# Product of probabilities and v in bank 2's upper half, attention's part of a step ahead of the chunk states, in an encoder layer on eight cores

### Which function is being tuned?

```python
D_MODEL, SEQ = 1024, 1024           # SSD: 32 heads of 64, 4 groups, state 128, chunks of 128
                                    # attention: 16 heads of 64, 4 kv heads, window 128
h = rmsnorm(x, pre_mix_norm)
z, xBC, dtf_raw, dtb_raw, q, k, v, gate_a, gate_b = split(h @ w_in)
xs, Bm, Cm = split(silu(depthwise_conv(xBC, conv_w, conv_b)))       # 5 taps
dt_f, dt_b = softplus(dtf_raw + dt_bias_f), softplus(dtb_raw + dt_bias_b)

# one direction of the scan, by chunks
CB = einsum('bclgn,bcsgn->bcgls', Cc, Bc)
y_diag = einsum('bcgls,bcgrls,bcsgrp->bclgrp', CB, decay_in, xdt)
states = einsum('bcsgn,bcsgr,bcsgrp->bcgrpn', Bc, decay_to_end, xdt)
y_off = einsum('bclgn,bcgrpn,bclgr->bclgrp', Cc, states_in, exp(a_cum))
# y = y_diag + y_off of both directions, + D_skip * xs
y_ssd = rmsnorm(y * silu(z), ssd_norm) @ w_ssd_proj

# attention, 4 query heads (r) to each of 4 kv heads (k)
scores = einsum('bnqkrd,bnskd->bnkrqs', qb, kwin) * D ** -0.5 + bias   # ALiBi, window mask
p = exp(scores - m)                                                    # m: maximum, with the sink
out = einsum('bnkrqs,bnskd->bnqkrd', p, vwin) / (sum(p) + exp(sink - m))
y_attn = out @ w_attn_proj

mix = (sigmoid(gate_a) * y_ssd + sigmoid(gate_b) * y_attn) @ w_out
x = x + rmsnorm(mix, post_mix_norm)
g, u = split(rmsnorm(x, pre_ffn_norm) @ w_ffn_in)
x = x + rmsnorm((silu(g) * u) @ w_ffn_out, post_ffn_norm)
```

### What does the change do?

The product of the probabilities and v goes to columns 256 to 511 of bank 2 and no longer to bank 6, and VectorE's `attn_out` reads it there. Bank 2 joins the banks passed on by `held`: the product CB of a B tile, `y_parts` and `pv` take it from each other. In every step the items of `MID[i]` are issued ahead of `state` and `y_parts` on TensorE, and ahead of `y_pair` and `decay_min` on VectorE. The orders on ScalarE and GpSimd stay as they were. The work itself is the same.

```diff
@@ -1067,7 +1067,7 @@
             def attn_out(a):
                 g, half = a // 2, a % 2
                 dve.wait_ge(S("pv_done"), a + 1)
-                ve.tensor_tensor(o_sb[:, g * QR:(g + 1) * QR, half, :], ps[:, 6, 0:QR * HEAD].rearrange("p (r e) -> p r e", e=HEAD),
+                ve.tensor_tensor(o_sb[:, g * QR:(g + 1) * QR, half, :], ps[:, 2, 256:512].rearrange("p (r e) -> p r e", e=HEAD),
                                  per_head(soft[:, a % 2, 4, :], HEAD), ALU.mult).then_inc(S("o_done"), 1)
 
             def o_low():
@@ -1130,11 +1130,11 @@
                 if i == 4:
                     dve.wait_ge(S("dist_done"), 2)
                 q = pair_y(i)
+                fill(MID[i])
                 if q is not None:
                     y_pair(q)
                 if pair_prep(i) is not None:
                     decay_min(pair_prep(i))
-                fill(MID[i])
                 turned_out(i - 1)
                 fill(END[i])
                 for n in beside(i):
@@ -1372,6 +1372,8 @@
                         pe.wait_ge(S("y_read"), 2 * j)
                     else:
                         pe.wait_ge(S("dt_dve"), 1)
+                    take(2)
+                    held[2] = ("cb_moved", j + 1)
                     te.matmul(ps[:, 2, 0:CHUNK], src[:, OWN, :], c_t[:, j, :], start=True, stop=True, skip_group_check=True
                               ).then_inc(S("cb_done"), 1)
                 if i:
@@ -1400,8 +1402,8 @@
             def y_parts(q):
                 g = q // 2
                 pe.wait_ge(S("cb_moved"), g + 1)
-                if q:
-                    pe.wait_ge(S("y_read"), q)
+                take(2)
+                held[2] = ("y_read", q + 1)
                 pe.wait_ge(S("w_done"), q + 1)
                 pe.wait_ge(S("x_own_done"), 2 * q + 2)
                 for r in range(4):
@@ -1511,13 +1513,14 @@
 
             def pv(a):
                 pe.wait_ge(S("pt_moved"), (a + 1) * QR)
-                take(6)
+                take(2)
                 for r in range(QR):
                     for kb in range(3):
-                        ins = te.matmul(ps[:, 6, r * HEAD:(r + 1) * HEAD], prob_t[:, r, kb * CHUNK:(kb + 1) * CHUNK],
+                        c = 256 + r * HEAD
+                        ins = te.matmul(ps[:, 2, c:c + HEAD], prob_t[:, r, kb * CHUNK:(kb + 1) * CHUNK],
                                         v_sb[:, kb, a * HEAD:(a + 1) * HEAD], start=kb == 0, stop=kb == 2, skip_group_check=True)
                 ins.then_inc(S("pv_done"), 1)
-                held[6] = ("o_done", a + 1)
+                held[2] = ("o_done", a + 1)
 
             def zg(j, half):
                 if half == 0:
```

### What did one profiled run look like?

How to read it: one execution, slowest core, us unless ns; L and a number is a source line. 1 busy time by engine, 2 the same in 40 slices (tenths; PEclk the granted TensorE clock), 3 DMA queues, 4 the chain that set the end, 5 groups by cost and what they waited for, 6 DMA issues and landing times.

```text
span 631.1 us, 8512 instructions; the slowest of 8 cores (619.4 to 631.1 us)
## 1 busy us (share of the span) xinstructions
PE 584.7 (93%) x2744; PEld 472.5 (75%) x2744; DVE 470.6 (75%) x615; ACT 344.8 (55%) x402; POOL 81.7 (13%) x71
## 2 busy tenths in 40 slices
PE   5989969699999999899999999999889899999895
PEld 2788847487787868678888888878668666888784
DVE  3979885777775746746666786779798996988883
ACT  3646235454472634434274555555597766877771
POOL 2000000103151030221040141031150000000000
PEclk9889979899999979889999999999989999999998
DMA  8942004241303000102043447333759999999970
GB/s 245 326 136 90 23 12 140 95 133 50 53 34 68 34 32 24 47 33 68 34 137 74 157 167 184 136 131 114 268 185 311 346 314 362 345 341 332 334 299 33
DMA packets 22156, 98.55 MB, mean 156 GB/s; under 512 B 2466, under 2 KB 2786, under 8 KB 16354
## 3 DMA queue, kind: packets, MB, share of 16 engines
q1 hardware_dynamic: 19730, 93.79, 44.1%
q10 hardware_dynamic: 2384, 4.23, 3.7%
HBM read 97.45 MB, written 0.56 MB: 155 GB/s over the span
## 4 chain that ended last, share of the span: by engine, by line
PE 63%; DVE 13%; DMA 12%; issue 6%; ACT 4%; SPq 1%; DVEq 0%; ACTq 0%
PE ps L1274 10%; PE ps L1275 10%; PE ps L1276 10%; DMA lraw<-wp 8%; PE ps L1282 6%; PE ps L1283 6%; PE ps L1285 6%; DMA wraw<-wp 3%; PE ps L1380 3%; DVE cacc L894 2%; PE ps L1498 2%; PE ps L1394 2%; PE ps L1517 2%; DVE wlo L875 2%; PE ps L1396 1%
## 5 line engine op out<-in xcount | busy, mean ns | idle before, releaser
L1274 PE MATMUL ps<-h_all,whi 128*128 128x512 f32 (+1 forms) x336 | 136.0, 405 | 2.0 <-DVE craw L904 1.1
L1275 PE MATMUL ps<-h_all,whi 128*128 128x512 f32 (+1 forms) x336 | 132.7, 395 | 0.0
L1276 PE MATMUL ps<-h_all,wlo 128*128 128x512 f32 (+1 forms) x336 | 132.5, 394 | 0.0
L875 DVE TENSOR_TENSOR wlo<-wraw,whi 128x1024 fp32r<-128x1024 f32 x76 | 98.0, 1318 | 28.1 <-ACT whi L483 27.6
L1154 DVE TENSOR_TENSOR llo<-lraw,lhi 128x2048 fp32r<-128x2048 f32 x45 | 101.8, 2288 | 14.3 <-ACT lhi L726 14.0
L894 DVE SCALAR_TENSOR_TENSOR cacc<-praw,cols_sb,cacc 128x1024 f32<-128x1024 f32 x80 | 104.4, 1305 | 9.8 <-ACT cacc L525 1.1
L726 ACT CAST lhi<-lraw 128x2048 fp32r<-128x2048 f32 x45 | 85.7, 1914 | 28.7 <-DMA lraw<-wp 25.3
L483 ACT CAST whi<-wraw 128x1024 fp32r<-128x1024 f32 x76 | 77.6, 1046 | 25.6 <-DMA wraw<-wp 22.6
L514 ACT COPY praw<-ps 128x512 f32<-128x512 f32 x40 | 23.4, 585 | 113.7 <-PE ps L1276 113.7
L1274 PEld LDWEIGHTS ps<-h_all,whi 128*128 128x128 f32 x336 | 64.7, 193 | 21.0 <-issue 8.8
L1276 PEld LDWEIGHTS ps<-h_all,wlo 128*128 128x128 f32 x336 | 64.8, 193 | 13.4
(11 more groups left out here) (237 smaller groups left out, 977.0 us busy)
## 6 DMA issues: line engine op xcount, KB each, us to landing
lraw<-wp SPq DMA_DIRECT2D x45, 1024.0 KB, 16.6
wraw<-wp SPq DMA_DIRECT2D x76, 512.0 KB, 4.9
seg<-cum_d ACTq DMA_DIRECT2D x16, 256.0 KB, 5.6
xr<-xt SPq DMA_DIRECT2D x4, 640.0 KB, 14.3
xr<-xt SPq DMA_DIRECT2D x4, 384.0 KB, 6.5
post<-post SPq DMA_DIRECT2D x2, 512.0 KB, 15.5
x_res<-x_own SPq DMA_DIRECT2D x1, 512.0 KB, 18.6
out<-result SPq DMA_DIRECT2D x2, 256.0 KB, 2.1
```

The source lines that it names most:

```text
L875: ve.tensor_tensor(wlo[n % RAW1][:], wraw[n % RAW1][:], whi[n % RING1][:].bitcast(F32), ALU.subtract).then_inc(S("w_lo_done"), 1)
L1274: te.matmul(dst, wh[:, w], cols_(h_hi, k), start=k == 0, stop=False, skip_group_check=True)
L1275: te.matmul(dst, wh[:, w], cols_(h_lo, k), start=False, stop=False, skip_group_check=True)
L1276: ins = te.matmul(dst, wl[:, w], cols_(h_hi, k), start=False, stop=k == KT - 1, skip_group_check=True)
```

### How fast was the old version?

| | |
|---|---|
| time, median of 3 runs | 634.14 us (631.22 to 644.66) |
| profiled execution | 632.61 us; span of its slowest core (7) 631.1 us |
| span of cores 0 to 7 | 619.4, 629.8, 630.0, 629.3, 620.0, 629.6, 621.3, 631.1 us |
| granted TensorE clock of cores 0 to 7, mean share of full | 0.976, 0.966, 0.970, 0.973, 0.971, 0.971, 0.974, 0.967 |
| TensorE matmuls busy | 584.7 us, 93% of the span |
| VectorE, ScalarE, GpSimd busy | 470.6, 344.8, 81.7 us |
| all idle time of TensorE before L1498 (`score`) that ended with L1070 (`attn_out`), cores 0 to 7 | 1.3, 1.3, 2.2, 2.2, 1.2, 2.4, 1.2, 2.5 us, each in 2 waits |

### What was predicted before the run?

TensorE was taken to bound the steps touched. Core 7 could gain 2.5 + 6.8 = 9.3 us, but core 2 only 3.4 us of clock and 2.2 of waits; the slowest core gains 6 to 7 us: 627.5 us, between 623 and 632.5.

### What happened to the run time?

Faster: a run takes 0.73% less time than it did.

| | before | after |
|---|---|---|
| time, median of 7 runs each on the same chip | 634.14 us (631.22 to 644.66) | 629.51 us (626.48 to 631.86) |
| ratio after to before | | 0.9927, 95% interval 0.9900 to 0.9954 |
| slowest core of the profiled execution | core 7, 631.1 us | core 6, 626.3 us |
| spans of cores 0 to 7, us | 619.4, 629.8, 630.0, 629.3, 620.0, 629.6, 621.3, 631.1 | 622.7, 614.2, 621.8, 609.9, 623.7, 617.6, 626.3, 617.3 |

So the change made the kernel faster by 0.7% (4.6 us between the medians; 2.9 to 6.3 us by the interval), within 2%.

A forecast was written before the change was run, and what follows sets the result against it.

The forecast's parts named there:

- the two waits of the scores in steps 8 and 10: TensorE's second score matmul, held up by bank 6 until `attn_out` has read: 0.62 and 1.88 us on core 7, both removed.
- the falls to half clock right behind: Core 7 behind the score waits in steps 8 and 10: 3.4 us lost behind each, 6.8 us to be regained.
- The rival that the prediction named: Steps 8 and 10: narrow matmuls, not waits, cause the clock drops; only 2.5 us won, about 631.5 us; no separate chance given.
- What the move was said to cost: VectorE: `y_pair` and `decay_min` 2 to 3 us later, costing little; decay weights needed some 18 us on, 5.5 us covers `y_pair`.
- The term that was too large: Whole kernel: the slowest core gains 6 to 7 us, carried to the end; core 2 goes from 630.0 to about 624.4 us.
- The gain inside the stretch: Core 2, steps 8 and 10: 3.4 us of clock and 2.2 us of waits regained.

### Why the prediction held, and which term of it was too large

**The main cause.** The kernel became 0.7% faster (634.14 to 629.51 us, ratio 0.9927, interval 0.9900 to 0.9954) because TensorE no longer idles for 1.2 to 2.5 us ahead of the second score matmul in steps 8 and 10 of the 20 tile steps, and above all because its clock no longer falls in or behind that idle time. From the first matmul that turns q over (step 3) to the first that turns o over (step 13), called the stretch here, the cores took 171.2 to 178.6 us before and 169.0 to 170.7 us after (medians 175.1 and 169.2). Over the eight cores the stretch became 5.3 us shorter in the mean: 1.7 us of waits, 3.2 us of granted clock below full, 0.4 us of neither. Both waits and lost clock are zero after the change on seven cores, and on the eighth 1.2 us of a wait is left without a fall.

**What was read from the profile before.** The prediction took the two waits of the scores in steps 8 and 10 (0.62 and 1.88 us on core 7) as gone, and with them the falls to half clock right behind (6.8 us on core 7), and it set the second above the first. That step held: the clock in the windows behind, 0.64 and 0.72 on core 7, is 1.00 after. Two experiments on the changed kernel show that the link is causal. With a wait put back ahead of the second score in steps 8 and 10, for 0.8 us in 13 of 16 places (8 cores, two steps) and for 1.5 to 1.8 us in the other three, the clock fell in 15 of 16. In step 6 of the same run, with the same matmuls and no wait, it fell on 1 core of 8. With about 2.2 us of matmuls in each step in place of the waits it fell nowhere in 16. The section "HAM oscillation — how this bites in real kernels" of the Trainium skill's page "TensorE: Matmul & The Clock Gate" tells of a kernel whose waits between groups of matmuls bring the clock down each time. The trace agrees in kind. In size it does not: that kernel's waits are of 3 to 5 us, those here of 0.6 to 2.5 us.

**How sure a fall is.** At full clock, a wait of 0.6 us came with a fall in 5 of 12 cases of the kernel before, a wait of 1.6 to 1.9 us in all 4; those of 2.1 to 2.5 us, made in step 6 by half of the change, in all 6 that could be read at full clock; the waits put back in the changed kernel in all 3 cases of 1.5 to 1.8 us and not in the one of 0.8 us; a wait of 0.7 us that the new order alone left in step 10 on one core, in its one case. At a clock already at 0.81 the shorter waits were enough: 12 of 12 at 0.8 us. In the long waits the fall often comes before the wait has ended. Core 6 of the changed kernel waited 1.2 us in step 5, behind matmuls of 512 columns and not near the narrow product with v, and its clock stayed; that is one case.

**The rival that the prediction named.** It was that the narrow matmuls of the product with v (64 columns each) draw the clock down by themselves. At full clock this is wrong for this kernel: in the changed kernel they stand in steps 6, 8 and 10 without a wait and no core falls (0 of 24), and the kernel before with its waits filled by matmuls of ones, which nobody reads, kept 1.00 on both cores that could be read and took 173.8 and 173.7 us, its work alone. It isn't wrong altogether. At 0.81, on the chips of the experiments, the clock fell in step 6 behind the narrow product and the scores without any wait on 3 of 6 cores of the run with filled waits, and on 1 of 8 of the run with waits put back in steps 8 and 10; in the 24 other such places of the experiments it did not. So what the runs show is an idle engine next to narrow matmuls, and the change took away the idle time. The order of the two is not settled: with the bank moved and the old order, the wait stands ahead of the product with v and behind the matmuls of y (64 and 256 columns), and the clock fell on all 8 cores. Whether a wait of 1 to 2 us with none but wide matmuls near it would do the same stays open, as does how much of the help of the matmuls of ones is that they end the wait and how much that they are wide.

**What the move was said to cost.** The prediction expected `y_pair` and `decay_min`, 2 to 3 us later on VectorE, to be harmless. They are: no wait of TensorE for them appears on any core in the stretch. What it didn't see is how near step 6 is to a wait. With the bank moved and the old order, the product with v waits 2.1 us there for VectorE to read y, and the stretch stays at 176.4 and 175.0 us on the two cores at full clock; with the new order and the old bank, the second score waits 2.3 to 2.5 us there for `attn_out`, which is stuck behind the convolution, and the stretch stays at 173.9 to 175.5 us on three cores and 177.5 us on a fourth. Only both together free the scores from `attn_out` and the product from y.

**The term that was too large.** The prediction gave the slowest core a gain of 6 to 7 us, from 631.1 us (core 7) to the 624.4 us at which it put core 2, and carried it to the end; 4.6 us were measured (2.9 to 6.3 us), hence 629.5 and not 627.5 us, still within 623 to 632.5 us. The gain inside the stretch was sized well: 5.6 us forecast for core 2, 5.9 us measured. What was mis-sized is the step from there to the slowest core. The prediction took it that cores 0 and 6 end at 619 to 621 us because they fall little in clock. But of the 10.6 us by which core 0 ended ahead of core 2 (619.4 and 630.0 us), the stretch made 3.8 us and the rest, from the turn of o to the end, 5.6 us (its start made the other 1.2 us). This spread of the rest is still there after the change, where no core loses clock in the stretch: the rest takes 311.4 to 317.8 us before and 310.6 to 317.3 us after, with means of 314.8 and 314.1 us. Cores 0, 4 and 6 end later than before, at 622.7, 623.7 and 626.3 us, and core 6 sets the time. Their stretch is shorter by 1.9, 3.8 and 0.5 us, but the rest is longer by 4.8, 5.9 and 4.7 us, while that of cores 1, 3, 5 and 7 is shorter by 3.8, 6.9, 3.1 and 4.7 us. From the slowest of before to the slowest of after the sum is: stretch 178.6 to 170.7, 7.9 us won; start of the stretch 137.2 to 138.8, 1.6 us given back; rest 315.3 to 316.8, 1.5 us given back; together 4.8 us.

In each pair of neighbours (0 and 1, 2 and 3, 4 and 5, 6 and 7) the core that comes first to the turn of o has the shorter rest, in both traces, by 0.2 to 6.2 us. It is each time the core on which ScalarE, which casts the weight pieces, waits less for their DMA: in the rest of the changed kernel, for example, 28 us on core 7 and 40 us on core 6. That the first core of a pair gets ahead of its neighbour at the weights in memory is a likely reason, but no run shows it. Which core it is changes from run to run: in seven runs of the changed kernel core 6 took 615.6 to 627.8 us and core 0 613.5 to 630.3 us, and the slowest core was 4.8 to 7.4 us above the mean of the eight (4.8 us in the profiled execution of before). So the 7.1 us by which the mean span fell between the two profiled executions (626.3 to 619.2 us) is partly luck of the run: to the mean of all seven, 621.3 us, it is 5.0 us, near the 5.3 us of the stretch.

### What carries over to other kernels?

Look at the granted clock in windows right behind each wait of TensorE, on all cores: a wait of 0.6 to 2 us next to narrow matmuls could cost more in clock than in itself here, and matmuls that nobody reads, put in its place, kept the clock at its level. When a buffer is moved to end one wait, list who holds the new place at each step; here the bank and the order had to change together. And when cores differ, a gain on the slow ones moves the place of last to another core: look at how much the part that the change does not touch differs between the cores before you carry a gain over to the slowest.

### What did the runs show of the hardware?

- The loss behind a wait came in lumps. Summed over a stretch it was 0, 1.7, 3.4, 5.1 or 6.8 us by core, at full clock ahead of the fall; after the fall the clock was 0.50 (1.2 GHz) for some 3 to 7 us (once 10 us) and then 1.00 again, although the matmuls stood densely all through.
- Most cores of the experiments' chips were at 0.81 for 130 to 170 us of the tile steps. Waits that cost 0.8 us brought the clock down from that level too. The Trainium skill's page "TensorE: Matmul & The Clock Gate", section "Seeing it yourself", tells of a peak-current limit that sets a die to 13/16 of full clock, 81.2%; the rows agree in the level. The page has it that the limit takes the whole die; in the run with the bank alone cores 0 and 1 stayed at 1.00 while cores 2 and 3 of their die were at 0.81, and the measurement decides.
- In the changed kernel on core 6, an operation of VectorE on 128x4 elements took 1.69 us, 0.16 us elsewhere, beside one of GpSimd that had begun 0.22 us earlier, and this made the only wait of TensorE left in the stretch:

```profile
168.68 1.90 POOL L424 TENSOR_TENSOR seg<-seg,acum_own 128x1024 f32<-128x1024 f32 x1 [18.81 <-DMA seg<-cum_d]
168.90 1.69 DVE L1059 TENSOR_TENSOR soft<-rows_sb,soft 128x4 f32<-128x4 f32 x1
...
172.93 1.11 PE L1510 MATMUL ps<-ident,prob 128*128 128x128 f32 x6 [1.17 <-ACT prob L601]
```

  The Trainium skill's page "SBUF — State Buffer", section "SBUF: two separate sides", says that VectorE and GpSimd share one pair of ports under an exclusive lock held for a whole instruction, and that an operation of VectorE with two SBUF inputs needs it against one of GpSimd that reads SBUF. The two rows agree: the small operation, which has two such inputs, ends where that of GpSimd does (170.59 and 170.58 us).
